# Gathered tokens of a mixture-of-experts loop as half rows on 128 partitions, turned in four products in place of eight

## The chip, the core and the metric

The kernel runs on one core of a Trainium2 chip. The metric is the device time of one execution in microseconds (us), as the median of several runs. The core has a matrix engine (TensorE, PE in the profile, with its weight loads shown as PEld), a vector engine (VectorE, DVE), a scalar engine (ScalarE, ACT), a general engine (GpSimd, POOL), a queue engine that issues transfers (SyncE, SP), and 16 DMA engines.

## The reference

One step of a hybrid encoder layer over 336 tokens (64 + 16 + 256) of 1024 channels: a recurrent branch and an attention branch, their merge, and then a mixture of 32 experts of which each token uses four. Only the last part matters here:

```python
logits = x2 @ w_router + b_router
top_v, top_i = lax.top_k(logits, 4)          # 4 of 32 experts for each token
gates = jax.nn.softmax(top_v, axis=-1)
# tokens are sorted by expert and padded to blocks; each block belongs to one expert e
gu = xb @ w_gu[e] + b_gu[e]                  # 1024 -> 2 x 1024
gate = jnp.minimum(gu[:, :D_FF], 7.0)
up = jnp.clip(gu[:, D_FF:], -7.0, 7.0)
hid = (up + 1.0) * gate * jax.nn.sigmoid(1.702 * gate)
y = hid @ w_dn[e] + b_dn[e]                  # 1024 -> 1024
# x = x + sum of the four y of each token, each times its gate; a last RMSNorm
```

Everything is float32. An expert's weights are 8 MB (gate and up) and 4 MB (down).

## The kernel before

The first third of the program (projections, recurrence, attention, router) ends at about 585 us. It writes the normed token rows to a DRAM table `x_rows` (336 rows of 1024 channels), and DVE works out a table `idx`: for each block and each of its 64 slots, the row of `x_rows` that belongs there. A slot without a token gets an index beyond the table, and the transfer leaves it out; slot 0 of an expert without tokens gets the last row.

Then a loop runs over blocks of 64 slots, each engine with its own loop over the same blocks. The profiled input has 39 blocks for 32 experts, so some experts have several blocks one after the other. A round of PE's loop, with the names of the code, is:

- `tokens_turned()`: the tokens of the next block, gathered into `xrow` (part of the buffer `r_v`), are turned into channels by slots in PSUM bank 0 (`xt_bank`), from which ACT copies them to `xg` (part of `r_kv`)
- `bias(b + 1)`: four products that put the next block's bias into banks 2 and 3; they wait for `m_read`, DVE's sign that it has read bank 3
- `hidden_turned(b)`: four turns of 128x128 of the block's hidden activations `hid` (also in `r_v`), once DVE has made them (`m_hid`)
- `gate_up(0)`, `down(0)` to `down(2)`, `gate_up(1)`, `down(3)`, `gate_up(2)` to `gate_up(7)`: each `gate_up(k)` multiplies one 1 MB piece of the next block's gate and up weights, each `down(j)` a 1 MB piece of this block's down weights

Each weight piece has one place in the buffer `ring`, which holds exactly one expert. SP issues piece k of the next expert when PE has used piece k of this one for the last time: the eight gate and up pieces in order, then the four down pieces. DVE's round is: `gt` from bank 2, `pick` (a comparison on 128x64), `up` from bank 3, then gate times sigmoid (line 1494), then `hid` (line 1497). ACT's round is: sigmoid, copy of the turned tokens (`tokens`), copy of the turned hidden activations, copy of the result to `yrow`. POOL's round is: wait until the tokens are turned (`m_gath`), copy one column of `idx` to `now` (line 2042), issue the gather of the block after the next into `xrow` (`rows_in`, line 2025), then, when the block's result is in `yrow`, copy an index column (line 2049) and issue the scatter of 128 half rows of 2 KB to `y_rows` (line 2053). A gather is 64 rows of 4 KB onto 64 partitions.

Of the kernel before, what the change touches and what calls it, by code (L numbers as in the profile page):

```python
# [17 lines left out]
U32 = mybir.dt.uint32  # L18
ALU = mybir.AluOpType
# [7 lines left out]
NT = TS + TP  # L27
# [6 lines left out]
NE, TOPK, BLK = 32, 4, 64  # L34
MAXB = NE + NT * TOPK // BLK
NB1 = MAXB + 2
# [7 lines left out]
_at = 0  # L44
for _name, _n in [("ident", 128), ("ones", 128), ("below", 128), ("cos", NT), ("sin", NT), ("swap", 128),
                  ("mask", NT), ("expert", NE), ("block", NB1), ("lane", 1),
                  ("slot", BLK), ("thr", 6), ("pad", 3), ("tok4", 12)]:
    CONST_AT[_name] = (_at, _n)
    _at += _n
CONST_N = _at  # L50
# [2 lines left out]
def constants():  # L53
    c = np.zeros((128, CONST_N), np.float32)

    def put(name, a):
        o, n = CONST_AT[name]
        c[:a.shape[0], o:o + n] = a

    put("ident", np.eye(128))  # L60
    put("ones", np.ones((128, 128)))
    put("below", np.triu(np.ones((128, 128)), 1))
    half = ROPE // 2
    pos = np.concatenate([TM + PAST + np.arange(TS), np.arange(TP)]).astype(np.float32)
    freq = np.float32(10000.0) ** (-np.arange(half, dtype=np.float32) / np.float32(half))
    ang = (pos[None, :] * freq[:, None].astype(np.float32)).astype(np.float32)
    put("cos", np.concatenate([np.cos(ang), np.cos(ang)] * 2))
    put("sin", np.concatenate([-np.sin(ang), np.sin(ang)] * 2))
    put("swap", np.kron(np.eye(2), np.roll(np.eye(ROPE), half, axis=0)))
    mask = np.zeros((64, NT))  # L70
    for c0, n in CHUNKS:
        mask[:, c0:c0 + n] = np.where(np.arange(64)[:, None] <= np.arange(n)[None, :], 0.0, NEG)
    put("mask", np.concatenate([mask, mask]))
    put("expert", np.tile(np.arange(NE), (128, 1)))
    put("block", np.tile(np.arange(NB1), (128, 1)))
    p = np.arange(128)[:, None]
    put("lane", p % 32)
    put("slot", np.tile(np.arange(BLK), (128, 1)))
    put("thr", np.tile(np.array([-1] + [BLK * n for n in range(1, 6)]), (128, 1)))
    first = np.repeat([c0 for c0, _ in ROWS], TOPK)[None, :]  # L80
    put("tok4", TOPK * (first + p - NT))
    put("pad", np.concatenate([TOPK * NT + p % BLK, 2 * (TOPK * NT + p % BLK) + p // BLK,
                               np.where(p % BLK, 2 * NT, NT - 1)], axis=1))
    return c

# [110 lines left out]
def build(nc, i, o, x_rows_dram, y_rows_dram):  # L197
    with ExitStack() as ctx:
# [10 lines left out]
        r_kv = sb("r_kv", [128, 3968])  # L209
        r_qk = sb("r_qk", [128, 16 * (NT + 3)])  # L210
        r_v = sb("r_v", [128, KD * NT])
# [24 lines left out]
        def cst(name, rows=128):  # L236
            at, n = CONST_AT[name]
            return const[0:rows, at:at + n]

        def r3(ap, a):  # L240
            return ap.rearrange("p (a b) -> p a b", a=a)
# [82 lines left out]
        idxf = r3(small(2 * NB1), 2)  # L324
        idx = r3(small(2 * NB1), 2)
# [18 lines left out]
        prod = r_o[:, 0:384].rearrange("p (t k e) -> p t k e", t=3, k=4)  # L344
        cmp6 = r_v[:, 2240:2240 + NE * 6].rearrange("p (e n) -> p e n", n=6)

        xg = r3(r_kv[:, 0:512], 8)
        hidT = r3(r_kv[:, 512:1024], 4)
        gt = r_kv[:, 1024:1536]
        up = r_kv[:, 2048:2560]  # L350
        sg = r_o[:, 0:512]
        gateT = r_o[0:NE, 2048:2048 + NT]
        hid = r_v[:, 0:512]
        xrow = r_v[0:BLK, 1216:2240]
        yrow = r_xt[:, 1280:1792]

        def up_w(k):
# [16 lines left out]
        banks = [ctx.enter_context(nc.psum_tensor(f"bank{b}", [128, 512], F32)) for b in range(8)]  # L374
# [11 lines left out]
        def taken(eng, *name):  # L386
# [30 lines left out]
        nblkT_set, cmpT_set, gates_norm, tab_d, idx_set, table_clear, be_set, idx_now = map(sem, (  # L417
            "nblkT_set", "cmpT_set", "gates_norm", "tab_d", "idx_set", "table_clear", "be_set",
            "idx_now"))
# [181 lines left out]
        def _(pe):  # L601
# [14 lines left out]
            def turn(out, src):  # L616
                return pe.transpose(out, src, ident[0:src.shape[0], 0:src.shape[0]])  # L617
# [130 lines left out]
            for hp in range(4):  # L748
# [6 lines left out]
                w = f"uq{hp // 2}"  # L755
# [20 lines left out]
                for n in range(4):  # L776
                    h, r = n // 2, n % 2
# [232 lines left out]

            def tokens_turned():

                for k in range(8):
                    ins = turn(xt_bank[:, BLK * k:BLK * k + BLK], xrow[:, 128 * k:128 * k + 128])
                ins.then_inc(m_gath, 1)

            taken(pe, "pend")
# [5 lines left out]
            def half(bank, t):  # L1023
                return bank[BLK * t:BLK * t + BLK, :]
# [9 lines left out]
            def gate_up(k, e):  # L1034

                pe.wait_ge(up_in[k], 16 * e + 16)
                w = up_w(k)
                if k < 7:
                    for q in range(4):
                        ins = pe.matmul(half(gate_bank if q < 2 else up_bank, q % 2), xg[:, k, :],  # L1040
                                        w[:, 512 * q:512 * q + 512], start=False, stop=False, skip_group_check=True)
                    ins.then_inc(m_up, 1)
                    return
                for bank_, q0, done in ((gate_bank, 0, m_gate), (up_bank, 2, m_up)):
                    for t in range(2):
                        ins = pe.matmul(half(bank_, t), xg[:, 7, :], w[:, 512 * (q0 + t):512 * (q0 + t) + 512],  # L1046
                                        start=False, stop=True, skip_group_check=True)
                    ins.then_inc(done, 1)

# [80 lines left out]
        def _(act):  # L1130
# [18 lines left out]
            def copy(out, src, scale=1.0):  # L1149
                return act.activation(out, src, ACT.Copy, scale=scale)  # L1150
# [275 lines left out]
            act.wait_ge(moe_tab, 1)  # L1426
            nb = act.value_load(nbi[0:1, 0:1].bitcast(I32), min_val=NE, max_val=MAXB)
            def tokens():
                return copy(xg[:, :, :], banks[0][:, :].rearrange("p (k s) -> p k s", k=8))

            act.wait_ge(m_gath, 1)
            signal(tokens(), m_xg, 1)
# [38 lines left out]
        def _(dve):  # L1471
            steps = [0]

            def step(ins):

                steps[0] += 1
                ins.then_inc(dve_step, 1)
                dve.wait_ge(dve_step, steps[0])
# [7 lines left out]
            def signal(ins, s, v):  # L1486
                ins.then_inc(s, 1)
                dve.wait_ge(s, v)

            def ts(out, a, s1, op0, s2=None, op1=ALU.bypass):  # L1490
                return dve.tensor_scalar(out, a, s1, s2, op0, op1)  # L1491
# [377 lines left out]
            step(dve.tensor_copy(nbi[0:1, 0:1].bitcast(I32), pend[0:1, NE - 1:NE]))  # L1869
            filled(dve, "tab")  # L1870
            tab = bank(("tab",))
            step(ts(idxf[0:BLK, 0, :], tab[0:BLK, 0:NB1], cst("pad", BLK)[:, 0:1], ALU.add, 0.25, ALU.mult))
            step(ts(idxf[0:BLK, 0, :], idxf[0:BLK, 0, :], -0.375, ALU.add, 12582912.0, ALU.add))
            step(ts(idxf[0:BLK, 0, :], idxf[0:BLK, 0, :], 12582912.0, ALU.subtract, cst("pad", BLK)[:, 2:3], ALU.min))
            signal(dve.tensor_copy(idx[0:BLK, 0, :].bitcast(U32), idxf[0:BLK, 0, :]), idx_set, 1)
            filled(dve, "be")
            take(ts(be, bank(("be",))[:, 0:NB1], float(NE - 1), ALU.min), "be")
            signal(dve.tensor_copy(bei[0:1, :].bitcast(I32), be[0:1, :]), moe_tab, 1)
# [80 lines left out]
        def _(pool):  # L1959
# [62 lines left out]

            def rows_in(column):

                pool.indirect_dma_start(xrow, None, x_rows_dram[:, :],  # L2025
                                        bass.IndirectOffsetOnAxis(ap=column[0:BLK, :].bitcast(U32), axis=0),
                                        bounds_check=NT - 1, oob_is_err=False).then_inc(m_xrow, 16)

            pool.wait_ge(x_sent, 48)
            pool.wait_ge(idx_set, 1)  # L2030
# [62 lines left out]
```

## Time and profile before

| | |
|---|---|
| time, median of 3 runs | 1679.26 us (1677.2 to 1681.03) |
| span of the profiled execution, first to last instruction | 1674.4 us |
| what lies around it, against the median of the runs | 4.9 us |
| PE busy | 1529.6 us, 91% of the span |
| DVE, ACT, POOL busy | 21%, 21%, 8% |
| data moved by DMA | 478.17 MB |

The profiled execution's own time is not given beside its span; 4.9 us is the median of the runs less the span. The span has three parts: all that comes before the loop (to about 590 us), the loop (to about 1641 us) and the last sums and stores. A share of busy time is a mean over these. In a view with a name such as `r_v L1497`, the name is the buffer that the instruction writes and the line the one that issued it, which can be a helper's.

### The profile page before, as it was taken

To read this page: it belongs to the slowest core of one execution; us is meant where nothing else is said; L and a number is where in the kernel's file an instruction comes from. 1 tells how busy PE (TensorE), PEld (TensorE's weight loads), DVE (VectorE), ACT (ScalarE), POOL (GpSimd) and SP (SyncE) were. 2 spreads that over 40 slices of the span, in tenths; PEclk is the share of its full clock that TensorE was granted. 3 is DMA by queue.
4 is the path that set the end of the run, shared out by engine and by line. 5 is a ranking of instruction groups with operands and counts; after the bars stand their busy time and mean duration, and the time that the engine had idled before them with its cause. 6 is when DMAs were issued, how large, how long until landed. Compare 5 with 4: busy or idle time off the path is not lost.

```text
span 1674.4 us, 20671 instructions
## 1 busy us (share of the span) xinstructions
PE 1529.6 (91%) x7178; PEld 703.5 (42%) x7179; DVE 354.8 (21%) x859; ACT 348.2 (21%) x672; POOL 125.6 (8%) x232
## 2 busy tenths in 40 slices
PE   8999999999999998887899988788999887998994
PEld 6676666666665433222233332222333222332331
DVE  2655422334211521010011010100111010101015
ACT  3535423534100211111111111101111110111111
POOL 0200000000000010000001000000101000010010
PEclk9999999999999999898999999889999997999996
DMA  7221232212464379999989899999899999579897
GB/s 262 92 79 57 95 109 78 76 51 101 139 237 166 134 288 409 416 419 407 417 311 415 353 415 417 412 411 421 312 368 393 412 414 402 215 309 411 324 409 265
DMA packets 92698, 478.17 MB, mean 286 GB/s; under 512 B 13096, under 2 KB 17053, under 8 KB 43507
## 3 DMA queue, kind: packets, MB, share of 16 engines
q1 hardware_dynamic: 84168, 461.47, 69.7%
q0 software_dynamic: 8096, 16.04, 2.9%
q8 instruction: 23, 0.38, 0.1%
q10 hardware_dynamic: 394, 0.15, 0.0%
q14 instruction: 17, 0.13, 0.0%
HBM read 472.06 MB, written 15.51 MB: 291 GB/s over the span
## 4 chain that ended last, share of the span: by engine, by line
PE 73%; DMA 18%; DVE 4%; issue 3%; SPq 1%; ACT 1%; ACTq 0%; DVEq 0%; POOLq 0%; POOL 0%
PE bank L613 28%; PE bank L1040 21%; DMA ring<-in_w_gate_up 17%; PE bank L1066 17%; PE bank L617 3%; PE bank L1046 1%; DVE r_kv L1494 1%; DVE r_v L1497 1%; PE bank L889 1%; DVE r_c L1497 1%; SPq L567 0%; PE bank L764 0%; DVE r_qk L1491 0%; SPq L574 0%; PE bank L884 0%
## 5 line engine op out<-in xcount | busy, mean ns | idle before, releaser
L1040 PE MATMUL bank<-ring,r_kv 128*64 128x512 f32 x2184 | 519.6, 623 | 89.7 <-DMA ring<-in_w_gate_up 89.0
L1040 PEld LDWEIGHTS bank<-ring,r_kv 128*64 128x64 f32 x2184 | 156.6, 142 | 397.7 <-issue 302.1
L1066 PE MATMUL bank<-ring,r_kv 128*64 128x512 f32 x1248 | 292.2, 612 | 0.7 <-ACT r_kv L1150 0.7
L613 PE MATMUL bank<-r_xt,ring 128*128 128x336 f32 x848 | 249.1, 448 | 1.1 <-ACT r_o L1150 0.9
L1491 DVE TENSOR_SCALAR r_kv<-bank 128x512 f32<-128x512 f32 (+1 forms) x80 | 55.0, 687 | 919.4 <-PE bank L1046 917.9
L613 PEld LDWEIGHTS bank<-r_xt,ring 128*128 128x128 f32 x848 | 158.1, 190 | 78.0 <-issue 5.6
L1066 PEld LDWEIGHTS bank<-ring,r_kv 128*64 128x64 f32 x1248 | 93.3, 144 | 198.2 <-issue 197.3
L1150 ACT ACTIVATE r_xt<-bank 128x512 f32<-128x512 f32 x39 | 23.3, 597 | 511.8 <-PE bank L1066 511.8
L1437 ACT ACTIVATE r_o<-r_kv 128x512 f32<-128x512 f32 x39 | 24.6, 631 | 318.2 <-DVE r_kv L1491 318.2
L617 PEld LDWEIGHTS bank<-const,r_v 64*128 64x128 f32 (+3 forms) x524 | 50.0, 157 | 77.2 <-DVE r_v L1497 43.9
L617 PE MATMUL bank<-const,r_v 64*128 64x64 f32 (+3 forms) x524 | 64.4, 259 | 10.6 <-DVE r_v L1497 10.4
L1046 PE MATMUL bank<-ring,r_kv 128*64 128x512 f32 x312 | 73.5, 592 | 0.0
L613 PE MATMUL bank<-ring 128*128 128x336 f32 (+2 forms) x288 | 69.1, 428 | 0.0
L1150 ACT ACTIVATE r_kv<-bank 128x512 f32<-128x512 f32 (+3 forms) x85 | 49.8, 586 | 91.5 <-PE bank L617 86.2
L613 PE MATMUL bank<-ring,r_kv 128*128 128x128 f32 (+4 forms) x192 | 59.2, 445 | 1.2 <-DVE r_kv L1494 1.2
L613 PEld LDWEIGHTS bank<-ring 128*128 128x128 f32 (+2 forms) x288 | 44.9, 188 | 20.8 <-issue 2.8
L1437 ACT ACT_TABLE_LOAD x39 | 50.0, 1283 | 12.8 <-ACT r_xt L1150 12.6
L1030 PE MATMUL bank<-bgu,r_qk 32*64 32x512 f32 x312 | 42.4, 612 | 9.1 <-DVE r_kv L1491 8.8
L2049 POOL COPY r_qk<-r_qk 128x1 uint32 x39 | 7.3, 186 | 559.2 <-ACT r_xt L1150 559.2
L2025 POOL DMA_INDIRECT r_v<-x_rows,r_qk x41 | 39.7, 968 | 47.1 <-POOL r_qk L2042 33.2
L2053 POOL DMA_INDIRECT y_rows<-r_xt,r_qk x39 | 40.4, 1037 | 34.4 <-POOL r_qk L2049 34.4
L613 PEld LDWEIGHTS bank<-ring,r_kv 128*128 128x128 f32 (+3 forms) x192 | 30.3, 182 | 28.8 <-issue 23.2
(257 smaller groups left out, 958.2 us busy)
## 6 DMA issues: line engine op xcount, KB each, us to landing
ring<-in_w_gate_up SPq DMA_DIRECT2D x256, 1024.0 KB, 16.4
ring<-in_w_down SPq DMA_DIRECT2D x128, 1024.0 KB, 14.6
ring<-in_w_in SPq DMA_DIRECT2D x12, 2048.0 KB, 8.0
ring<-in_w_proj_b SPq DMA_DIRECT2D x2, 2048.0 KB, 7.8
ring<-in_w_proj_a SPq DMA_DIRECT2D x2, 2048.0 KB, 9.7
ring<-in_w_out SPq DMA_DIRECT2D x2, 2048.0 KB, 8.0
ring<-y_rows SPq DMA_DIRECT2D x8, 512.0 KB, 9.1
ring<-in_w_uq SPq DMA_DIRECT2D x2, 1152.0 KB, 9.2
```

The lines of the kernel that those rows point to most:

```text
L613: ins = pe.matmul(out, l, r, start=(n == 0), stop=(n == len(pairs) - 1), **kw)
L617: return pe.transpose(out, src, ident[0:src.shape[0], 0:src.shape[0]])
L1030: pe.matmul(half(gate_bank if q < 2 else up_bank, q % 2), pick[32 * q:32 * q + 32, :], bgu[32 * q:32 * q + 32, :], start=True, stop=False, ...
L1040: ins = pe.matmul(half(gate_bank if q < 2 else up_bank, q % 2), xg[:, k, :], w[:, 512 * q:512 * q + 512], start=False, stop=False, skip_gr ...
L1046: ins = pe.matmul(half(bank_, t), xg[:, 7, :], w[:, 512 * (q0 + t):512 * (q0 + t) + 512], start=False, stop=True, skip_group_check=True)
L1066: ins = pe.matmul(half(out_bank, t), hidT[:, 2 * (j % 2) + s, BLK * h:BLK * h + BLK], w[:, s, 512 * t:512 * t + 512], start=(j == 0 and s ...
L1150: return act.activation(out, src, ACT.Copy, scale=scale)
L1437: act.activation(sg, gt, ACT.Sigmoid, scale=ALPHA).then_inc(m_sig, 1)
L1491: return dve.tensor_scalar(out, a, s1, s2, op0, op1)
L1497: return dve.scalar_tensor_tensor(out=out, in0=a, scalar=s, in1=b, op0=op0, op1=op1)
L2025: pool.indirect_dma_start(xrow, None, x_rows_dram[:, :], bass.IndirectOffsetOnAxis(ap=column[0:BLK, :].bitcast(U32), axis=0), bounds_check ...
L2053: pool.indirect_dma_start(y_rows_dram[:, :], bass.IndirectOffsetOnAxis(ap=now[:, 1:2].bitcast(U32), axis=0), yrow, None, bounds_check=8 * ...
```

## The change

A gather now brings two half rows of 2 KB for each slot: slot s has channels 0 to 511 on partition s and channels 512 to 1023 on partition 64 + s. The DRAM table is read as 672 half rows, and the index table holds 2 x row + half, worked out on 128 partitions in as many DVE instructions as before. `tokens_turned` issues four products with data of 128 partitions in place of eight of 64. The turned tokens stand in the bank in another order (k, half, slot), which the reads of `xg` follow. The constants' table has one more column.

```diff
-    put("pad", np.concatenate([TOPK * NT + p % BLK, 2 * (TOPK * NT + p % BLK) + p // BLK,
-                               np.where(p % BLK, 2 * NT, NT - 1)], axis=1))
+    put("pad", np.concatenate([TOPK * NT + p % BLK - 1.5, 2 * (TOPK * NT + p % BLK) + p // BLK,
+                               np.where(p % BLK, 16 * NT, TOPK * (NT - 1)), p // BLK], axis=1))
...
-        xg = r3(r_kv[:, 0:512], 8)
+        xg = r_kv[:, 0:512].rearrange("p (k h s) -> p k h s", k=4, h=2)
...
-        xrow = r_v[0:BLK, 1216:2240]
+        xrow = r_v[:, 1216:1728]
+        x_halves_dram = x_rows_dram.rearrange("t (h d) -> (t h) d", h=2)
...
-                for k in range(8):
-                    ins = turn(xt_bank[:, BLK * k:BLK * k + BLK], xrow[:, 128 * k:128 * k + 128])
+                for k in range(4):
+                    ins = turn(xt_bank[:, 128 * k:128 * k + 128], xrow[:, 128 * k:128 * k + 128])
                 ins.then_inc(m_gath, 1)
...
-                        ins = pe.matmul(half(gate_bank if q < 2 else up_bank, q % 2), xg[:, k, :],
+                        ins = pe.matmul(half(gate_bank if q < 2 else up_bank, q % 2), xg[:, k % 4, k // 4, :],
...
-                return copy(xg[:, :, :], banks[0][:, :].rearrange("p (k s) -> p k s", k=8))
+                return copy(r_kv[:, 0:512], banks[0][:, :])
...
-            step(ts(idxf[0:BLK, 0, :], tab[0:BLK, 0:NB1], cst("pad", BLK)[:, 0:1], ALU.add, 0.25, ALU.mult))
-            step(ts(idxf[0:BLK, 0, :], idxf[0:BLK, 0, :], -0.375, ALU.add, 12582912.0, ALU.add))
-            step(ts(idxf[0:BLK, 0, :], idxf[0:BLK, 0, :], 12582912.0, ALU.subtract, cst("pad", BLK)[:, 2:3], ALU.min))
-            signal(dve.tensor_copy(idx[0:BLK, 0, :].bitcast(U32), idxf[0:BLK, 0, :]), idx_set, 1)
+            step(ts(idxf[:, 0, :], tab[:, 0:NB1], cst("pad")[:, 0:1], ALU.add, cst("pad")[:, 2:3], ALU.min))
+            step(ts(idxf[:, 0, :], idxf[:, 0, :], 0.5, ALU.mult, 25165824.0, ALU.add))
+            step(ts(idxf[:, 0, :], idxf[:, 0, :], 25165824.0, ALU.subtract, cst("pad")[:, 3:4], ALU.add))
+            signal(dve.tensor_copy(idx[:, 0, :].bitcast(U32), idxf[:, 0, :]), idx_set, 1)
...
-                pool.indirect_dma_start(xrow, None, x_rows_dram[:, :],
-                                        bass.IndirectOffsetOnAxis(ap=column[0:BLK, :].bitcast(U32), axis=0),
-                                        bounds_check=NT - 1, oob_is_err=False).then_inc(m_xrow, 16)
+                pool.indirect_dma_start(xrow, None, x_halves_dram,
+                                        bass.IndirectOffsetOnAxis(ap=column.bitcast(U32), axis=0),
+                                        bounds_check=2 * NT - 1, oob_is_err=False).then_inc(m_xrow, 16)
```

PE's order at the head of a round, before the change; the shape is that of the result, the name after the arrow the buffers that are read, `x7` means seven more of the same, and the names in brackets are semaphores that are waited for:

```order
L617 MATMUL bank0<-const,r_v 128x64 [waits m_xrow]
L617 MATMUL bank0<-const,r_v 128x64 x7
L1105 REGISTER_ALU
L1028 REGISTER_ALU [waits m_read]
L1030 MATMUL bank2<-bgu,r_qk 64x512 [waits m_pick]
L1030 MATMUL bank2<-bgu,r_qk 64x512
L1030 MATMUL bank3<-bgu,r_qk 64x512 x2
L617 MATMUL bank1<-const,r_v 128x128 [waits m_hid]
L617 MATMUL bank1<-const,r_v 128x128 x3
```

The same place with the change (all line numbers are higher by one):

```order
L618 MATMUL bank0<-const,r_v 128x128 [waits m_xrow]
L618 MATMUL bank0<-const,r_v 128x128 x3
L1106 REGISTER_ALU
L1029 REGISTER_ALU [waits m_read]
L1031 MATMUL bank2<-bgu,r_qk 64x512 [waits m_pick]
L1031 MATMUL bank2<-bgu,r_qk 64x512
L1031 MATMUL bank3<-bgu,r_qk 64x512 x2
L618 MATMUL bank1<-const,r_v 128x128 [waits m_hid]
L618 MATMUL bank1<-const,r_v 128x128 x3
```

Eight turns have become four, and nothing behind them has moved: the bias still waits for `m_read` and the hidden turns for `m_hid`.

POOL's order in its loop, before the change:

```order
L2040 ISA [waits m_gath]
L2042 ISA [waits m_xrow]
L2042 COPY r_qk<-r_qk 128x1
L2044 ISA
L2025 DMA r_v<-x_rows,r_qk 64x1024 [waits idx_now]
L2047 REGISTER_ALU
L2049 ISA [waits m_yrow]
L2049 COPY r_qk<-r_qk 128x1
L2051 REGISTER_ALU
L2053 DMA y_rows<-r_xt,r_qk 2690x512 [waits idx_now]
```

With the change only the gather's shape is another, 128x512 in place of 64x1024; its place in the order is the same.

## Rows read from the trace of the kernel before

**Rows 1.** What PE waited for over the span: us in total, times, longest

```profile
PE bank L1040 <- DMA ring<-in_w_gate_up: 89.0, 17, 7.1
PE bank L617 <- DVE r_v L1497: 10.4, 39, 1.5
PE bank L1030 <- DVE r_kv L1491: 8.8, 38, 0.2
...
PE bank L617 <- DMA r_v<-x_rows,r_qk: 0.3, 1, 0.3
```

**Rows 2.** Windows: stretch, length, busy us of each engine, granted clock, DMA share, GB/s

```profile
976.00:1161.00 185.00, 151.90 (x696) 50.97 (x694) 17.00 (x30) 22.24 (x30) 15.45 (x24) 0.89 1.01 415
1161.00:1304.00 143.00, 140.22 (x702) 49.07 (x700) 17.00 (x30) 22.36 (x31) 15.44 (x24) 1.00 0.92 364
```

**Rows 3.** Timeline of PE, head of a round that waits for weights

```profile
722.74 0.75 PE L617 MATMUL bank<-const,r_v 128*128 128x128 f32 x4 [0.23 <-DVE r_v L1497]
727.88 2.83 PE L1040 MATMUL bank<-ring,r_kv 128*64 128x512 f32 x6 [4.40 <-DMA ring<-in_w_gate_up]
```

**Rows 4.** Timeline of PE, head of a round that waits for no weights

```profile
1241.20 1.89 PE L1046 MATMUL bank<-ring,r_kv 128*64 128x512 f32 x8
1243.01 0.71 PE L617 MATMUL bank<-const,r_v 64*128 64x64 f32 x8
1243.95 1.09 PE L1030 MATMUL bank<-bgu,r_qk 32*64 32x512 f32 x8 [0.23 <-DVE r_kv L1491]
1245.27 0.74 PE L617 MATMUL bank<-const,r_v 128*128 128x128 f32 x4 [0.23 <-DVE r_v L1497]
```

**Rows 5.** Timeline of DVE, the same head of a round

```profile
1243.13 0.69 DVE L1491 TENSOR_SCALAR r_kv<-bank 128x512 f32<-128x512 f32 x1
1243.74 0.68 DVE L1494 TENSOR_TENSOR r_kv<-r_kv,r_o 128x512 f32<-128x512 f32 x1
1244.52 0.69 DVE L1497 SCALAR_TENSOR_TENSOR r_v<-r_kv 128x512 f32<-128x512 f32 x1
```

**Rows 6.** Chain that ended last, head of another such round: start, us

```profile
1197.90 0.75 PE bank L617 x4
1198.65 1.87 PE bank L1040 x8
1200.51 5.15 PE bank L1066 x24
```

**Rows 7.** Timeline of PE ahead of the loop: eight turns and what follows

```profile
558.83 1.04 PE L617 MATMUL bank<-const,r_c 128*128 128x128 f32 x8
559.71 7.03 PE L613 MATMUL bank<-ring,r_kv 128*80 128x512 f32 x16
```

**Rows 8.** POOL: its timeline in the round of rows 4; its two copies, grouped

```profile
1244.07 0.39 POOL L2042 COPY r_qk<-r_qk 128x1 uint32 x1 [8.30 <-PE bank L617]
...
L2042 POOL COPY r_qk<-r_qk 128x1 uint32 x39 | 15.4, 395 | 335.5 <-PE bank L617 335.5
L2049 POOL COPY r_qk<-r_qk 128x1 uint32 x39 | 7.3, 186 | 559.2 <-ACT r_xt L1150 559.2
```

**Rows 9.** POOL's queue in windows 1245.3:1253 (gather) and 1234.7:1242 (scatter): packets, MB, share

```profile
q0 software_dynamic: 80, 0.18, 8.8%
...
q0 software_dynamic: 80, 0.23, 7.9%
```

**Rows 10.** Issue to landing over the span: lines 2025 (gathers), 2053 (scatters)

```profile
DMA to landing us min/median/max: 2.9/7.0/9.3
...
DMA to landing us min/median/max: 2.8/6.6/7.8
```

**Rows 11.** Chain that ended last, into the first round: start, us

```profile
586.57 2.86 DMA r_v<-x_rows,r_qk
589.48 0.72 PE bank L617 x8
```

**Rows 12.** Chain that ended last, the last block's down products: start, us

```profile
1641.60 10.12 PE bank L1066 x32
```

More of the change, by code:

```diff
@@ L46 @@
                   ("mask", NT), ("expert", NE), ("block", NB1), ("lane", 1),
-                  ("slot", BLK), ("thr", 6), ("pad", 3), ("tok4", 12)]:
+                  ("slot", BLK), ("thr", 6), ("pad", 4), ("tok4", 12)]:
     CONST_AT[_name] = (_at, _n)
@@ L1045, in gate_up @@
                     for t in range(2):
-                        ins = pe.matmul(half(bank_, t), xg[:, 7, :], w[:, 512 * (q0 + t):512 * (q0 + t) + 512],
+                        ins = pe.matmul(half(bank_, t), xg[:, 3, 1, :], w[:, 512 * (q0 + t):512 * (q0 + t) + 512],
                                         start=False, stop=True, skip_group_check=True)
```

## The prediction

> **What bounds the kernel now.** I read the waits of PE first, since PE is busy for 91% of the span. One entry is large: 17 times PE waits for a piece of gate and up weights, 89.0 us in all. Two small ones come back in nearly every round: 0.2 us before the bias (line 1030) for DVE's reading of the `up` bank (line 1491), and a similar one before the hidden turns (line 617) for `hid` (line 1497), 39 times, 10.4 us in all. The turns of the gathered tokens (also line 617) wait for their gather once in the whole program, 0.3 us: the first gather [rows 1].
>
> The windows then show two kinds of rounds. From 976 to 1161 us, where PE waits for weights, six rounds (696 products at about 118 a round) take 30.8 us each (185 / 6), and the DMA engines are busy all the time at 415 GB/s: these rounds are limited by the stream of weights. From 1161 to 1304 us six rounds take 23.8 us each (143 / 6), PE is busy for 140.2 of 143 us, and PE is the limit [rows 2]. Of 39 blocks, 38 rounds of PE's loop: 17 wait for weights, 21 do not.
>
> In a round of the first kind, PE has done its hidden turns at 723.49 us and then stands still for 4.40 us until weights land [rows 3]. All that stands ahead of this wait, the token turns too, can become shorter or 4 us longer without moving the end.
>
> In a round of the second kind the head matters. `gate_up(7)` ends at 1243.09 us (1241.20 + 1.89). The token turns begin at 1243.01 and end at 1243.72. The bias begins only at 1243.95, since DVE's reading of the `up` bank ends at 1243.82. It ends at 1245.04, and the hidden turns begin at 1245.27, since `hid` is ready at 1245.21 [rows 4, 5]. So from the end of `gate_up(7)` to the hidden turns the length is set by DVE: `up` 0.69, then the product at line 1494, then `hid`, 2.1 us from 1243.13 to 1245.21. PE's token turns and bias lie inside this time, each followed by 0.23 us of standing still. The chain of waits says the same in another round: it comes from DVE into the four hidden turns at 1197.90 and goes on to `gate_up(0)` [rows 6]; no token turn stands in it. The token turns are a PE task that nobody waits for, save in the first round.
>
> **The change, term by term.**
>
> *Four turns for eight, on PE.* Now: 0.71 us for eight [rows 4]. The nearest row for four wide ones is ahead of the loop: eight turns of 128x128 begin at 558.83 and the next group begins at 559.71, so 0.88 us for eight, 0.44 for four [rows 7]. The same reckoning for the present eight of 64: eight share 0.71 us, of which the last one's way through takes some 0.16 as in rows 7 (1.04 less 0.88), so 0.55 before the next could begin. The saving is 0.55 - 0.44 = 0.11 us for each block, and I take that. Bounds: the four hidden turns, which read with a step of two, take 0.74 us to their end, 0.03 more than now [rows 4]; and if a wide turn cost no more than a narrow one, four would take half of 0.71, 0.36 us, a saving of 0.35. Wherever it falls, the bias still waits for DVE until 1243.95: the 0.23 us of standing still before it becomes 0.34. It would cost time only if the turns became longer by over 0.23 us. 38 rounds x 0 = 0 us.
>
> *First round.* Here PE waits for the first gather and everything after waits for PE: 0.11 us less from the turns [rows 11]. The gather itself landed 2.86 us after its issue; the quickest scatter, which already has the new form of 128 half rows, took 2.8, the quickest gather 2.9 [rows 10]. I take 0 for it, with 0.3 us either way. Sum: -0.1 us.
>
> *The gather's shape.* What I must exclude is that twice as many pieces load the DMA engines in the 17 rounds where these are full. The scatter is the template: 128 pieces of 2 KB. In windows around one of each, both have 80 packets: the gather 0.18 MB and 8.8% of 16 engines over 7.7 us, 10.8 us of one engine; the scatter 0.23 MB and 7.9% over 7.3 us, 9.2 us of one engine [rows 9]. So the two half rows of neighbouring slots evidently share a packet, and a byte in half rows costs no more than one in whole rows (40 us a MB against 60). Cost 0. Upper bound: a gather at twice its engine time, 10.8 / 16 = 0.7 us in 17 full rounds, 11.5 us; I give that little weight, since the scatter's row says the contrary. The landing (median 7.0 against 6.6 us, rows 10) is hidden by a whole round: the gather is issued behind POOL's copy, which ends at 1244.46, and needed at the next token turns, a round of 23.8 us after these.
>
> *DVE's index table.* As many instructions, on 128 partitions in place of 64, with the same elements for each partition. Cost 0; they stand on the path once, so that even 0.05 us for each of four would be 0.2 us.
>
> *ACT, POOL.* ACT's copy of the turned tokens has the same elements; it can begin 0.1 us sooner, and PE needs it only at `gate_up(0)`. POOL's copy at line 2042 is let go by the token turns, 0.35 us after their end (1243.72 to 1244.07). It takes 395 ns, where the equal copy of line 2049 takes 186 [rows 8]. It lies beside DVE's product of line 1494, which runs to 1244.42; `hid` follows at 1244.52, some 0.06 us after POOL's copy has ended (1244.46) [rows 5, 8]. I read it as POOL waiting for that DVE instruction. If it comes 0.11 us sooner, at 1243.96, it is still 0.22 us behind the start of line 1494, so it should only wait longer (about 0.5 us) and end where it ends now: 0 us.
>
> Sum: 0 (loop) - 0.1 (first round) = -0.1 us on the profiled execution, whose span is 1674.4 us, with 4.9 us between that and the median of the runs. I predict 1679.2 us.
>
> **Rivals.**
>
> *The saved PE time reaches the end (faster).* For it: in 21 rounds PE is the limit by its busy share. Against it: the 0.23 us waits behind the turns. If it did, 21 x 0.11 = 2.3 us (1677.0), which is still no measurable change; with the most that a turn can save, 21 x 0.35 = 7.4 us, 1671.9; in all 39 blocks at 0.11, 4.3 us, 1675.0. Only the larger ones count as faster. 0.11.
>
> *POOL's copy gets ahead of DVE's product (slower).* Place: line 2042 against line 1494. If the token turns end over 0.33 us sooner than now (1244.07 - 1243.74), POOL's copy starts before the product, and the product, which stands in the chain that sets the head of the round, waits for it: 0.19 us (186 ns) in each of 21 rounds, 3.9 us, so 1683.2. The turns save 0.11 by my row and 0.35 only at the bound, where it would just begin. [...] 0.04.
>
> *PE loses its high clock (slower).* PE stands still 0.11 us longer in each head of a round, and turns take less of it. [...] In the 21 other rounds it is granted in full now (1.00 in rows 2). [...] 0.03.
>
> *The gather's pieces cost DMA time (slower).* As above: at most 11.5 us, 1690.7; from a third of that on (0.23 us in each of the 17 rounds) it can be measured. 0.05.
>
> [...]
>
> **How the numbers follow.** A measurement of this kernel tells about 0.2%, 3.4 us, from no change. No change within that: 0.77, at 1679.2. Faster: 0.11. Slower: 0.04 + 0.03 + 0.05 = 0.12. The range from 1675.0 (the saving in all blocks on the path) to 1683.2 (the POOL rival) also holds the spread of the runs before, 3.8 us; what lies outside has some 1 in 10.
>
> **What would show it.** Four turns on the 128x128 shape from 1243.0 to about 1243.6 in the same round, and the wait before the bias at 0.3 to 0.35 us in place of 0.23; rounds of 23.8 and 30.8 us as before; the hidden turns still released by `hid`; 80 packets to a gather; line 2042's copy longer, 0.5 us, and line 1494 unmoved against `up`. Wrong would be: a PE round shorter than 23.6 us, a shorter DVE chain, more packets on POOL's queue with longer full rounds, or a granted clock under 1.00 between 1161 and 1304 us.

## The result, and the profile after

The changed kernel takes 1664.9 us (median of 6 runs, 1661.05 to 1670.52), the kernel before in the same comparison 1679.12 us (6 runs, 1673.05 to 1681.03). The ratio is 0.9934, with a 95% interval of 0.9916 to 0.9953: faster by 0.66%, some 11 us. The two medians are 14.2 us apart; a second comparison of the same two kernels (the table below) has 1666.08 against 1676.79 us and again 0.9934, and the two profiled executions differ by 11.1 us, so I go by 11. The forecast was no change, 1679.2 us.

The turns did roughly what was forecast. This is the head of a round that waits for no weights in the changed kernel, first PE, then DVE, then POOL (timelines; start us, us; the lines are higher by one):

```profile
1236.86 0.66 PE L618 MATMUL bank<-const,r_v 128*128 128x128 f32 x4
1237.80 1.09 PE L1031 MATMUL bank<-bgu,r_qk 32*64 32x512 f32 x8 [0.28 <-DVE r_kv L1492]
1239.12 0.75 PE L618 MATMUL bank<-const,r_v 128*128 128x128 f32 x4 [0.23 <-DVE r_v L1498]
...
1237.59 0.68 DVE L1495 TENSOR_TENSOR r_kv<-r_kv,r_o 128x512 f32<-128x512 f32 x1
1238.37 0.69 DVE L1498 SCALAR_TENSOR_TENSOR r_v<-r_kv 128x512 f32<-128x512 f32 x1
...
1237.87 0.45 POOL L2043 COPY r_qk<-r_qk 128x1 uint32 x1 [8.25 <-PE bank L618]
```

Four turns take 0.66 us where eight took 0.71, and the 0.05 us are given back at once: the wait before the bias is 0.28 us in place of 0.23 [rows 4]. POOL's copy is longer (0.45 us against 0.39) and `hid` still starts 0.78 us behind the product at line 1495 (1238.37 - 1237.59), as before (1244.52 - 1243.74 in rows 5).

The time came from elsewhere. In the waits of PE (us in total, times, longest), the one for weights (line 1041) fell from 89.0 us in 17 waits to 78.5 in 17 [rows 1]:

```profile
PE bank L1041 <- DMA ring<-in_w_gate_up: 78.5, 17, 6.2
PE bank L1031 <- DVE r_kv L1492: 10.8, 38, 0.3
```

The windows of the same two stretches of the program (length, busy us, granted clock, DMA share, GB/s) answer to rows 2:

```profile
971.00:1155.00 184.00, 154.31 (x684) 50.81 (x682) 17.00 (x30) 22.23 (x30) 16.21 (x24) 0.90 1.01 421
1155.00:1299.00 144.00, 140.91 (x684) 48.56 (x682) 17.00 (x30) 23.17 (x32) 16.38 (x25) 1.00 0.92 368
```

In the stretch where the DMA engines are always busy they now move 421 GB/s in place of 415. The whole loop can be measured between the first and the last of the 39 `hid` instructions of DVE (timelines of the kernel before, then of the changed one):

```profile
612.61 0.69 DVE L1497 SCALAR_TENSOR_TENSOR r_v<-r_kv 128x512 f32<-128x512 f32 x1
1639.42 0.69 DVE L1497 SCALAR_TENSOR_TENSOR r_v<-r_kv 128x512 f32<-128x512 f32 x1
```

```profile
612.82 0.69 DVE L1498 SCALAR_TENSOR_TENSOR r_v<-r_kv 128x512 f32<-128x512 f32 x1
1629.52 0.69 DVE L1498 SCALAR_TENSOR_TENSOR r_v<-r_kv 128x512 f32<-128x512 f32 x1
```

That is 1026.81 us before and 1016.70 after, 10.1 us less, out of 11.1 between the spans (1674.4 and 1663.3). In both kernels 21 of the 38 rounds last 23.68 us, as from one `hid` to the next in the chain of the changed one:

```profile
1191.00 0.70 DVE r_v L1498
...
1214.69 0.70 DVE r_v L1498
```

I call the other 17, which wait for weights, full rounds. They take (1026.81 - 21 x 23.68) / 17 = 31.15 us before and 30.55 after: 0.6 us less on their mean (single ones lie between 28.6 and 33.3 us in both kernels). The remaining 1.0 us stands behind the loop, and it is no gain of the gather's: the last 32 down products take 8.61 us in the chain and not 10.12 [rows 12], but over all thirteen profiles of this document they take 7.11 to 10.12 us whatever the gather is (7.11 with the turns alone, 9.94 with the gather alone). The first gather lands as before [rows 11]:

```profile
585.24 2.81 DMA r_v<-x_rows,r_qk
...
1631.70 8.61 PE bank L1067 x32
```

What happens inside a full round is seen around one gather. The next rows are windows of 8.5 us from the issue of the gather of a block with all 64 slots filled, in the middle of the stream of weights: GB/s in 40 slices, then packets, MB and mean, then POOL's own queue. First the kernel before:

```profile
GB/s 501 386 347 578 347 347 540 386 386 463 386 424 424 424 424 424 386 424 424 366 482 328 251 308 328 116 251 289 347 270 308 251 386 77 347 463 386 386 501 347
DMA packets 474, 3.15 MB, mean 370 GB/s; under 512 B 58, under 2 KB 58, under 8 KB 122
q0 software_dynamic: 80, 0.26, 10.9%
```

The changed kernel, same block:

```profile
GB/s 463 347 424 540 270 501 463 308 463 463 463 347 424 501 347 386 540 308 463 366 405 501 308 482 289 540 289 482 501 347 424 463 347 424 540 308 463 463 386 386
DMA packets 531, 3.56 MB, mean 418 GB/s; under 512 B 65, under 2 KB 65, under 8 KB 129
q0 software_dynamic: 80, 0.26, 7.8%
```

The gather has 80 packets and 0.26 MB in both, as forecast. Before, the rate falls to between 77 and 390 GB/s for some 3 us (14 slices of 0.21 us) while the rows arrive, and 0.41 MB less comes in (3.15 against 3.56), about 1 us of the stream. After, nothing is to be seen of the gather but its own bytes. So the stream was held up by the gathers of before, and its rate is not by those of after. Of the 80 packets 64 carry 4 KB in both, that is one row before and two half rows after; one took 228 ns on the mean before and 163 after (worked out from the records of these windows). Over the whole span POOL's queue has 8096 packets in both pages (after, with MB and share):

```profile
q0 software_dynamic: 8096, 16.05, 2.7%
```

### The profile page after: what moved, and what is told of

The parts are those of the page before. It is cut to its first block, busy times and chain, and to the rows that moved or that the text cites. A ratio compares the mean times of both kernels' runs of the same rounds, so it can differ in the third digit from the quotient of the medians.

```text
span 1663.3 us, 20351 instructions
## 1 busy us (share of the span) xinstructions
PE 1528.0 (92%) x7018; PEld 696.8 (42%) x7019; DVE 354.9 (21%) x859; ACT 347.9 (21%) x672; POOL 131.0 (8%) x232
## 3 DMA queue, kind: packets, MB, share of 16 engines
q0 software_dynamic: 8096, 16.05, 2.7%
## 4 chain that ended last, share of the span: by engine, by line
PE 74%; DMA 17%; DVE 4%; issue 3%; SPq 1%; ACT 1%; ACTq 0%; DVEq 0%; POOL 0%; POOLq 0%
PE bank L614 28%; PE bank L1041 22%; PE bank L1067 17%; DMA ring<-in_w_gate_up 16%; PE bank L618 3%; PE bank L1047 1%; DVE r_kv L1495 1%; DVE r_v L1498 1%; PE bank L890 1%; DVE r_c L1498 1%; PE bank L927 1%; SPq L568 0%; PE bank L765 0%; SPq L575 0%; DVE r_qk L1492 0%
## 5 line engine op out<-in xcount | busy, mean ns | idle before, releaser
L1041 PE MATMUL bank<-ring,r_kv 128*64 128x512 f32 x2184 | 520.2, 623 | 79.2 <-DMA ring<-in_w_gate_up 78.5
L618 PEld LDWEIGHTS bank<-const,r_v 128*128 128x128 f32 (+2 forms) x364 | 43.2, 165 | 77.2 <-DVE r_v L1498 44.1
L618 PE MATMUL bank<-const,r_v 128*128 128x128 f32 (+2 forms) x364 | 61.5, 294 | 10.7 <-DVE r_v L1498 10.4
L2050 POOL COPY r_qk<-r_qk 128x1 uint32 x39 | 7.6, 194 | 544.7 <-ACT r_xt L1151 544.7
L2026 POOL DMA_INDIRECT r_v<-x_rows,r_qk x41 | 42.6, 1039 | 47.5 <-POOL r_qk L2043 33.3
L2043 POOL COPY r_qk<-r_qk 128x1 uint32 x39 | 17.4, 445 | 335.0 <-PE bank L618 335.0
```

The costliest lines, as they stand in the source:

```text
L2026: pool.indirect_dma_start(xrow, None, x_halves_dram, bass.IndirectOffsetOnAxis(ap=column.bitcast(U32), axis=0), bounds_check=2 * NT - 1, o ...
```

## The experiments

All were compared over 5 rounds with the kernel before. Full rounds are worked out as above, from the first and last `hid` of one profiled execution. The table gives the medians of each kernel and of the kernel before beside it. The kernels with the gather alone, the turns alone, whole rows on 32 to 95 or 64 to 127, and the one without gathered rows leave tokens or channels out of the result; but for the turns and gathers named, the instructions are the same.

A full round comes from one execution. The single times of the kernel before lie between 1670.5 and 1681.03 us, which over 17 full rounds is 0.6 us a round; the gather of before stands in the table twice, with 31.15 and 31.02 us. The expectations of the first four runs give 31.3 and 30.7 us for what is 31.15 and 30.55 by this reckoning.

| kernel | us | before, us | ratio (95%) | full round, us |
|---|---|---|---|---|
| before | | | 1 | 31.15 |
| changed | 1664.9 | 1679.12 | 0.9934 (0.9916 to 0.9953) | 30.55 |
| gather alone | 1666.56 | 1675.46 | 0.9945 (0.9931 to 0.996) | 30.58 |
| turns alone | 1677.54 | 1675.46 | 1.001 (0.9995 to 1.0024) | 31.02 |
| dealt, partitions 0 to 63 | 1673.52 | 1675.46 | 0.999 (0.998 to 0.9999) | 30.96 |
| whole rows, 32 to 95, dealt | 1663.26 | 1675.46 | 0.9926 (0.9913 to 0.9938) | 30.37 |
| whole rows, 64 to 127 | 1677.19 | 1675.55 | 1.0014 (1.0003 to 1.0025) | 31.41 |
| whole rows, 32 to 95, in order | 1668.96 | 1675.55 | 0.9963 (0.9948 to 0.9978) | 30.83 |
| gathered rows left out | 1656.61 | 1675.55 | 0.9897 (0.9878 to 0.9916) | 30.05 |
| halves, dealt | 1660.28 | 1675.55 | 0.9918 (0.99 to 0.9936) | 30.36 |
| halves, packed | 1674.31 | 1676.79 | 0.9987 (0.9974 to 1.0) | 30.98 |
| changed, again | 1666.08 | 1676.79 | 0.9934 (0.9915 to 0.9954) | 30.57 |
| halves dealt, again | 1660.47 | 1676.79 | 0.9898 (0.9876 to 0.992) | 30.42 |

### Gather or turns

The gather alone: the changed kernel with eight narrow turns.

```diff
-                for k in range(4):
-                    ins = turn(xt_bank[:, 128 * k:128 * k + 128], xrow[:, 128 * k:128 * k + 128])
+                for k in range(8):
+                    ins = turn(xt_bank[:, BLK * k:BLK * k + BLK], xrow[0:BLK, 128 * (k % 4):128 * (k % 4) + 128])
```

> The gather of the change (128 half rows of 2 KB) with eight products of 64 columns as before; PE turns channels 0 to 511 twice and leaves 512 to 1023 out. If the gain sits in the transfer (theory A: 64 rows of 4 KB hold the stream of weights up, 128 half rows do not), this kernel is as fast as the changed one: ratio 0.993 to before, full rounds of 30.7 us in place of 31.3. If it sits in the turns (theory B), it is as slow as before: ratio 1.000, full rounds of 31.3 us.

The turns alone: the kernel before with four wide turns.

```diff
-                for k in range(8):
-                    ins = turn(xt_bank[:, BLK * k:BLK * k + BLK], xrow[:, 128 * k:128 * k + 128])
+                for k in range(4):
+                    ins = turn(xt_bank[:, 128 * k:128 * k + 128], r_v[:, 1216 + 128 * k:1216 + 128 * k + 128])
```

> The gather of before (64 rows of 4 KB), with four products of 128x128, which read 128 partitions, of which the upper 64 are never written by the gather; half of the channels is left out of the result. Theory A: ratio 1.000, full rounds of 31.3 us; the wait before the bias grows from 0.23 to 0.28 us. Theory B: ratio 0.993.

The gather alone gives 0.9945, the turns alone 1.001. The wait before the bias in the turns alone is the one of the changed kernel, and it bought nothing:

```profile
PE bank L1030 <- DVE r_kv L1491: 10.8, 38, 0.3
```

All of the gain that can be measured is the transfer's; theory B has fallen.

### Which property of the transfer

The kernel before with consecutive slots four partitions apart. The order of slots is a table of constants, which the index tables and the result's scatter follow:

```diff
-    put("slot", np.tile(np.arange(BLK), (128, 1)))
+    slot_of = np.zeros(BLK, int)
+    for s in range(BLK):
+        slot_of[4 * (s % 16) + s // 16] = s
+    put("slot", np.tile(slot_of, (128, 1)))
...
+    q = slot_of[p % BLK]
+    put("pad", np.concatenate([TOPK * NT + q, 2 * (TOPK * NT + q) + p // BLK,
+                               np.where(q, 2 * NT, NT - 1)], axis=1))
```

> The kernel before with another order of slots on the same 64 partitions: consecutive slots go to partitions 4 apart, so that the filled slots of a block that is not full (34 of 64 on the mean) are spread over all 64 partitions. Theory A1, the transfer is slow because it writes partitions 0 to 63 alone: ratio 1.000, full rounds of 31.3 us. Theory A2, the filled rows, which stand on the lowest partitions, all fall to a few of the 16 DMA engines: ratio 0.994 or less, full rounds of 30.7 us.

Whole rows onto partitions 32 to 95:

```diff
+        slot_of[(0 if s % 16 < 8 else 32) + 4 * (s % 8) + s // 16] = s
...
-                pool.indirect_dma_start(xrow, None, x_rows_dram[:, :],
+                pool.indirect_dma_start(r_v[32:96, 1216:2240], None, x_rows_dram[:, :],
```

> The kernel before with whole rows of 4 KB gathered onto partitions 32 to 95, the slots dealt so that the filled ones stand half below and half above partition 64. PE goes on reading partitions 0 to 63, so a part of the tokens is left out of the result. Theory A1 (writing only the lower half of the partitions is what costs): full rounds near 30.7 us, ratio 0.994. Theory A3 (the size of a piece, 4 KB against 2 KB, or its reading from DRAM costs): ratio 1.000, full rounds of 31.3 us.

Dealing on partitions 0 to 63 gives 0.999: little, and much less than theory A2 asked. Whole rows of 4 KB, read as before and in as many packets, but onto partitions 32 to 95, give 0.9926: all of the gain without half rows (here with the slots dealt too; the run in order follows below). Theory A3 (the size of a piece) has fallen. Around the gather of the same full block (packets and mean of all queues; POOL's queue) first the dealt kernel on 0 to 63, with the dip:

```profile
DMA packets 474, 3.15 MB, mean 371 GB/s; under 512 B 57, under 2 KB 57, under 8 KB 121
```

then the one on 32 to 95, without:

```profile
DMA packets 532, 3.56 MB, mean 419 GB/s; under 512 B 65, under 2 KB 65, under 8 KB 129
q0 software_dynamic: 80, 0.26, 7.8%
```

### Lower half, lowest quarter, or spread

Whole rows onto 64 to 127 (`r_v[64:128, 1216:2240]` as the target, nothing else changed):

> The kernel before with whole rows of 4 KB gathered onto partitions 64 to 127, in the order of before; PE goes on reading partitions 0 to 63, so the tokens are left out of the result. Theory A1 (64 rows on one half of the partitions, whichever half, crowd some of the ways into the buffer): ratio 1.000, full rounds of 31.1 us. Theory A4 (partitions 0 to 31, which the rows of before use and the run onto 32 to 95 did not, are the dear ones, whatever the spread): ratio 0.993, full rounds of 30.5 us.

Whole rows onto 32 to 95, without dealing:

> Whole rows onto partitions 32 to 95 as in the fourth experiment, but slots in order, so that the first 32 slots stand on partitions 32 to 63 alone; a part of the tokens is left out of the result. Theory A1: a block with few tokens gains nothing, a full one all, so between the two: ratio 0.995 to 0.999, full rounds of 30.6 to 31.0 us. Theory A4: ratio 0.993, as with the slots dealt, full rounds of 30.4 us.

The upper half is no better than the lower (1.0014), with the same dip around the gather of the full block:

```profile
DMA packets 470, 3.11 MB, mean 365 GB/s; under 512 B 59, under 2 KB 59, under 8 KB 123
```

Nothing is special about partitions 0 to 31, then: theory A4 has fallen. In order on 32 to 95 the gain is a half (0.9963). A full block reaches all of 32 to 95, and there the dip is gone:

```profile
DMA packets 532, 3.56 MB, mean 419 GB/s; under 512 B 65, under 2 KB 65, under 8 KB 129
```

A block of 34 tokens fills 32 to 63 and two more, all but two rows in the lower half, and the mean full round is 0.46 us longer than with the slots dealt (30.83 against 30.37). But no dip comes back with such a block. These are windows around the gather of one (0.14 MB), in the kernel before and then in order on 32 to 95:

```profile
DMA packets 527, 3.40 MB, mean 400 GB/s; under 512 B 96, under 2 KB 96, under 8 KB 129
...
DMA packets 555, 3.56 MB, mean 419 GB/s; under 512 B 104, under 2 KB 104, under 8 KB 137
```

So the order of slots costs time in another way than the dip; the packed kernel below shows which.

### What the gathered bytes cost in all

```diff
-                                        bounds_check=NT - 1, oob_is_err=False).then_inc(m_xrow, 16)
+                                        bounds_check=0, oob_is_err=False).then_inc(m_xrow, 16)
```

> The kernel before with its gathers issued and waited for as before, but all rows except row 0 of the table left out, so that hardly any token is brought in: what the gathered bytes cost in all. The bytes that the gathers bring in 17 full rounds are some 2.4 MB (0.14 MB for each), at 420 GB/s 5.7 us beside the 10 us that the change saves: ratio 0.990, full rounds of 30.2 us. If the gather's crowding were something else than its bytes (theory C, its issue by POOL), ratio 1.000.

Ratio 0.9897, full rounds 30.05 us, where 0.990 and 30.2 were expected. The gathers of before thus cost 1.1 us of a full round, of which the bytes alone, 0.14 MB at 420 GB/s, are 0.33. The change takes 0.6 of the 1.1. Theory C has fallen: issue and small packets remained (80 packets on POOL's queue) and the time did not.

### Spread as the dose

The changed kernel with slots dealt (the constants of the third experiment), which computes all that the reference asks:

> The changed kernel with the slots dealt as in the third experiment, so that the filled ones of a block with few tokens are spread over all partitions of each half. Theory A1 with evenness as its measure: a little faster than the changed one, ratio 0.992 to before, full rounds of 30.4 us in place of 30.55. If evenness over the two halves is all: the same as the changed one, 0.993.

The changed kernel with slots packed, its constant:

```diff
+        slot_of[4 * (s // 8) + s % 4 + 32 * (s // 4 % 2)] = s
```

> The changed kernel with the slots packed: each eight slots in order stand on four partitions and on the four that are 32 higher, so that a block with few tokens fills few groups of partitions. Theory A5 (two runs of four partitions 32 apart share one way into the buffer, and what counts is the most that one way gets): a block of 34 slots puts 8 half rows, 16 KB, on one way against 6 in order and 5 dealt, so slower than the changed kernel: ratio 0.995 to 0.997, full rounds of 30.7 to 30.9 us. Theory A6 (only the share of the two halves counts): as the changed kernel, 0.993 and 30.55 us.

The changed kernel and the dealt one, beside it on the same chip:

> The changed kernel, on the same chip as the packed and the dealt one: ratio 0.9934 as before, full rounds of 30.55 us, on either theory.

> The changed kernel with dealt slots again, beside the other two. Theory A5: 0.992, full rounds of 30.35 us, that is 3 us less than the changed kernel. Theory A6: no difference from the changed kernel, so that the eighth run was chance.

Packing undoes nearly all of the change: 0.9987 where 0.995 to 0.997 was expected, full rounds 30.98 us where 30.7 to 30.9 was. The gather is still 128 half rows, and all partitions are still written by full blocks; only the partitions that a block with few tokens uses have been moved.

The rate of the stream does not show this loss. The packed kernel in the window of above (as rows 2), around the gather of a block of 0.14 MB, and in PE's wait for weights:

```profile
971.00:1155.00 184.00, 148.66 (x666) 49.29 (x664) 17.02 (x30) 22.24 (x30) 16.26 (x24) 0.89 1.01 421
...
DMA packets 550, 3.56 MB, mean 419 GB/s; under 512 B 98, under 2 KB 98, under 8 KB 132
...
PE bank L1045 <- DMA ring<-in_w_gate_up: 89.3, 17, 5.9
```

The DMA engines bring the same 421 GB/s as in the changed kernel, and yet PE waits 89.3 us for weights in place of 78.5. What differs is how far apart the shares of one piece land. The trace has 16 landing events for each transfer, as many as there are DMA engines, and PE waits for the last. The table has the mean rate over 8.5 us from the issue of a gather, for the full block and for three blocks of 0.11 to 0.14 MB, and the median time from the first to the last of the 16 events of a weight piece, over the pieces that land between 1120 and 1150 us, near the end of the second stretch of full rounds:

| kernel | GB/s, full block | GB/s, three small blocks | first to last event, us |
|---|---|---|---|
| before | 370 | 400, 401, 394 | 3.2 |
| dealt, partitions 0 to 63 | 371 | 391, 388, 394 | 3.2 |
| whole rows, 32 to 95, in order | 419 | 419, 421, 421 | 5.1 |
| whole rows, 32 to 95, dealt | 419 | 421, 421, 420 | 1.5 |
| changed; again | 418 | 419, 418, 417 | 3.6; 3.9 |
| halves, packed | 416 | 419, 421, 418 | 8.3 |
| halves, dealt (1.5 us); again | 419 | 420, 421, 421 | 2.1 |

So there are two losses. With all rows on one half of the partitions the rate itself falls (before, dealt on 0 to 63, and on 64 to 127, which has 365 GB/s around the full block). With rows on both halves the rate stays, but an uneven order lets some of the 16 shares fall behind: in the packed kernel the events are 4.0 us apart between 1000 and 1030 us and 8.3 between 1120 and 1150, while the dealt one stays at 1.9 and 2.1. The stretch of weights is then moved in the same time, and its last share is late. The change took away the first loss: the events of the changed kernel are no closer than before (3.6 against 3.2 us). Dealing the half rows takes most of the second as well.

The sum of PE's waits for weights is not a measure by itself: it is 82.2 us in the dealt kernel, more than the 78.5 of the changed one, though the dealt one is the faster of the two. PE's busy time goes the other way, 1518.9 against 1528.0 us.

```profile
PE bank L1045 <- DMA ring<-in_w_gate_up: 82.2, 17, 6.3
```

Theory A6 has fallen. The dealt kernel was the faster one on the same chip, 1660.47 us (1658.96 to 1662.63) against 1666.08 (1664.51 to 1668.29), and in its earlier comparison, where the changed kernel did not run beside it, it was at 0.9918 of before. It beats the kernel before by 1.0% and 0.8%.

| gather | most on one group | 30.05 + that | measured |
|---|---|---|---|
| whole rows, 0 to 63, in order (before; turns alone) | 24 KB | 30.99 | 31.15, 31.02 |
| whole rows, 64 to 127, in order | 24 KB | 30.99 | 31.41 |
| whole rows, 0 to 63, dealt | 20 KB | 30.83 | 30.96 |
| whole rows, 32 to 95, in order | 16 KB | 30.67 | 30.83 |
| halves, packed | 16 KB | 30.67 | 30.98 |
| halves, in order (changed twice; gather alone) | 12 KB | 30.52 | 30.55, 30.57, 30.58 |
| whole rows, 32 to 95, dealt | 12 KB | 30.52 | 30.37 |
| halves, dealt | 10 KB | 30.44 | 30.36, 30.42 |

Most rows come within 0.16 us, about what two executions with the same gather differ by. Two do not: the rows on 64 to 127 are 0.42 us above, the packed kernel 0.31, which puts it beside the dealt one on 0 to 63 that the account holds to be slower. So the sizes are not shown, only the direction. In the packed kernel the scatter of the results uses the same order of slots, which the account leaves out and no run tested alone; around three of its scatters the stream has 423, 422 and 422 GB/s, as in the changed kernel (421, 422, 420). The direction of the packed and dealt runs agrees with the count (8.3 and 2.1 us between the events), and so does the dip on either half (370 and 365 GB/s) and its absence on 32 to 95 (419), but no run compared it with other ways to group the partitions. Which DMA engine carries which row is in no view here, so whether the crowding is in an engine's queue, in the way into the buffer, or in both, stays open.

## Why the prediction was wrong, step by step

- *What bounds the kernel*: right. 17 full rounds limited by the stream of weights, 21 limited by PE, with DVE's chain at their head. But of the gather, which shares the DMA engines with the weights in the full rounds, I asked only whether the new form is dearer, and not what the old one costs there.
- *Four turns for eight*: 0 us from them, right (1.001 in the run with the turns alone). The saving was mis-sized, 0.11 us forecast and 0.05 measured: the wait before the bias went to 0.28 us, not to 0.34.
- *First round*: forecast -0.1 us, measured +0.2 (first `hid` at 612.82 against 612.61), which tells nothing: over the thirteen profiles it starts between 610.01 and 616.83 us. The gather's landing, 2.81 against 2.86 us, was as forecast.
- *The gather's shape*: this step failed. It read "Cost 0. Upper bound: a gather at twice its engine time", and gave the term a bound on the side of a loss alone, though nothing in it ruled out a gain. Its own reckoning had a hint in it, 60 us of engine time a MB for the gather of before and 40 for the scatter. I used it to show that half rows are no dearer, and did not ask why whole rows on 64 partitions are. It is not the whole row: on 32 to 95 whole rows have the share of the half rows, 7.8% of the window against 10.9% before. The term measured -0.6 us on the mean of 17 full rounds, -10.1 us, because the rows on one half of the partitions had lowered the rate of the weights (370 GB/s against 418 around a full block).
- *80 packets, and two half rows to a packet*: right, 8096 packets on POOL's queue in both kernels.
- *The time around the span*: 4.9 us was the median less one profiled span. In the changed kernel one and the same execution has 1665.19 us and a span of 1663.3, so 1.9 us lie around it; the other 3 us were the spread of the runs. That does not carry the miss, since the two spans themselves differ by 11.1 us.
- *Index table, ACT, POOL*: no part of the difference. POOL's copy takes longer (445 ns on the mean against 395, forecast 0.5 us; group of the changed kernel: busy us, mean ns, idle before) and `hid` did not move.

```profile
L2043 POOL COPY r_qk<-r_qk 128x1 uint32 x39 | 17.4, 445 | 335.0 <-PE bank L618 335.0
```

- *Rivals*: the faster one that I had (PE time reaching the end) did not happen. The one that did was missing: the transfer of before holding up others. A chance of 0.11 for faster, and a lower end at 1675.0, followed from that. The 0 us for the turns were right for the reason given, the waits for DVE behind them. The upper end of the range, 1683.2, rests on 0.19 us in each of 21 rounds for DVE's product waiting for POOL's copy; no run shows this term. In the changed kernel the copy (1237.87) began behind the product (1237.59) as before, and the product still started 0.61 us behind the reading of the `up` bank (1237.59 - 1236.98; before, 1243.74 - 1243.13 in rows 5). PE did not lose its clock either: the granted clock is 1.00 between 1155 and 1299 us, as it was between 1161 and 1304 [rows 2]. The trace of before has 0.50 from 727.88 to 731 us, behind the wait of 4.40 us [rows 3].

## What to carry to other kernels

Where a stretch is limited by a stream of DMA, every other transfer beside it is a term, in its sign as well as its size: ask which partitions it writes, and look at the rate around one such transfer, not over the stretch. Then look at how far apart the shares of one piece land, since a late share cost time here at a full rate (at 421 GB/s in both, full rounds of 30.98 us with the events 8.3 us apart, in the packed kernel, against 30.55 with 3.6). A gather of 64 rows onto one half of the partitions cost the stream three times its bytes (1.1 us for 0.33 us of bytes); spread over both halves, and with the filled slots dealt out in place of in order, most of this is gone (full rounds of 30.36 and 30.42 us against 30.05 without any rows); the dealing is a change of constants alone. And when a row shows that the old form is dearer than the new one, that difference is a forecast.

## What was not expected of the hardware

- A small gather took the rate over 8.5 us of a full stream to 370 and 365 GB/s when its rows went to partitions 0 to 63 and 64 to 127, and not when the same rows went to 32 to 95 (419).
- With 128 half rows and the same bytes, the order of slots, which gather and scatter share, moved the time from 1660.47 us (dealt) over 1666.08 (in order) to 1674.31 (packed) on one chip, at the same 421 GB/s in the changed and the packed kernel; what moved was the time between the first and the last of a weight piece's 16 landing events (2.1, 3.9 and 8.3 us).
- POOL's packets on a gather and a scatter are 80 whether the pieces are 64 of 4 KB or 128 of 2 KB.
